# A hybrid decoder block on eight cores: the last q pieces by token tile, attention moved ahead, W_o cast in DRAM, a second residual buffer

## The chip, the cores and the metric

The kernel runs on one Trainium2 chip, on all eight NeuronCores. Each core computes one of the eight sequences of the batch with the same program; the cores exchange nothing. The metric is the device time of the slowest core in microseconds, as the median of several runs.

Engines: PE is TensorE (matmuls), DVE is VectorE, ACT is ScalarE, POOL is GpSimd, SP is SyncE. SP and POOL each issue DMAs in the order of their own queue; a DMA that casts f32 to bf16 is issued by POOL, a transposing DMA by SP.

## The reference

One decoder block over x (8 x 2048 x 2048, f32), cut to what matters:

```python
xn = rms_norm(x, g_pre_mix)
q, k, v, u = split(xn @ w_in)            # 1024, 256, 256, 1024 columns
q, k = rotary(q), rotary(k)
attn = window_attention(q, k, v, sinks)  # 16 heads of 64, 4 kv heads, window 128
y = s5_ssm(u)                            # 64 groups, 64 complex states each
z = gelu(y)
ssm = z * sigmoid(z @ w_glu + b_glu)
mix = concat[rms_norm(attn), rms_norm(ssm)] @ w_o
h = x + rms_norm(mix, g_post_mix)
out = h + rms_norm(swiglu(rms_norm(h, g_pre_ffn)), g_post_ffn)   # hidden width 5632
```

## The kernel before, in words

A sequence is cut into 16 token tiles of 128. Matmuls run in bf16. The stages, with the lines of the code:

1. **Input (604 to 790).** `xnorm` normalizes each token tile and transposes it on TensorE into `xnT` (features on partitions, all 2048 tokens). `proj_u` makes u, which goes to DRAM in the layout of the SSM.
2. **SSM (716 to 921).** `prep` makes the operators of 4 pairs of groups, `ssm_pair` runs one of 32 pairs: tables of sine and cosine (`ssm_tab`, on ScalarE and GpSimd), matmuls, a scan on VectorE, matmuls again. After each fourth pair eight stores write z of that block to DRAM.
3. **v, k and q (796 to 837).** `load_h` loads 256 columns of `w_in` into one of two buffers `wh`; `proj_h` runs over the 16 token tiles with 16 matmuls of 256 columns each. k and the four q pieces go through `rope` (ScalarE copy, VectorE and GpSimd products, a sum) and a transposing DMA into `kT` or `qT`. These matmuls fill TensorE beside the SSM. The order is v, k, q piece 0, 1, 2, 3, each over all tokens.
4. **z and GLU (924 to 965).** `zconv` reads z back, turns it on TensorE and applies GELU into `zT`. `glu` runs over 4 token blocks of 512 and 8 output blocks of 128: 8 matmuls, tanh on ScalarE, product on VectorE into `M1`, a square, and a matmul with ones that sums the squares. `M1` lies in the upper half of `xnT`, so it can be written only where no q piece has to read any more. One `sgb` and, in turn, the PSUM bank in place take the tanh; there are two `sqb`.
5. **Attention (973 to 1019).** Per token tile four steps (one kv head each): 4 score matmuls, maximum on VectorE, exp on ScalarE, two selects for the mask on GpSimd, a transposing DMA of `Pb` into `PT`, 8 value matmuls. At the end of the tile the result is normalized and transposed back into `qT`.
6. **Output projection (1022 to 1065).** `oproj(tt)` loads a tile of x into `xr`, makes four quarters of 512 columns with 16 matmuls each in two PSUM banks in turn, takes squares on ScalarE and evicts into `Ab` on VectorE. Then the residual add `xr = Ab * r + xr`, a store to `hscr`, the second norm into `hn` and a transposing DMA into `hnT`. `load_wo` brings `w_o` in 16 halves, cast from f32 in the load.
7. **Feed-forward (1068 to 1254).** Gate and up products in the seven-product form on 2 x 2 blocks (`unit`), the down projection (`down`), twice for 1024 tokens each.

**What sets the order.** Nothing is written out by hand. Every operation is recorded in `Prog` with what it reads and writes, and `schedule` builds one fixed order per engine and queue from estimated durations (`cost`, and `dur` and `nb` for DMAs) and from the priority `P.prio` that was in force (the lower the earlier). At run time every engine and queue follows its list strictly and waits on semaphores. The priorities around the change: SSM pairs 10 to 41; v 200, k 210, q pieces 220 to 250; `zconv` 215; `w_glu` loads 255; attention tiles 0 and 1 (`LOOK = 2`) 400 and 410; `glu` 405; then for each tt attention(tt + 2) at 510 + 10 tt and oproj(tt) at 515 + 10 tt.

Of the kernel before, what the change touches and what calls it, by code (L numbers as in the profile page):

```python
# [16 lines left out]
BASE = 17408  # L17
# [53 lines left out]
class Prog:  # L71
# [180 lines left out]
    def dma(self, out, in_, q="sync", rk=(), wk=(), cast=False, **kw):  # L252
# [9 lines left out]
        op.dur = (1.5 if tr else 0.6) if q == "sync" else 1.0  # L262
        op.nb = nb / (200.0 if tr else 250.0) / 1000.0
# [5 lines left out]
    def schedule(self):  # L269
# [18 lines left out]
        while left:  # L288
# [39 lines left out]
            if op.dma:  # L328
                if e == "sync":
# [6 lines left out]
                    op.fin = hw_free + 1.9  # L336
# [117 lines left out]
NT = 16  # L454
# [21 lines left out]
LOOK = 2  # L476


def build_nc():
    nc = bass.Bass("TRN2", target_bir_lowering=False)  # L480
# [38 lines left out]
    with ExitStack() as st:  # L519
# [16 lines left out]
        wh = [sb("wh", WSO + 8 * KB * i, [128, 16, 256], BF16) for i in range(2)]  # L536
# [3 lines left out]
        gat = sb("gat", CO, [128, 1024], F32)  # L540
# [252 lines left out]
        qr = [sb("qr", RK + 6144 + 512 * i, [128, 256], BF16) for i in range(4)]  # L793
        nh_ = [0]

        def load_h(segs, rk=()):
            w = wh[nh_[0] % 2]
# [7 lines left out]
        def rope(bk, tt):  # L805
            rr, rA, rB = rbuf[tt % 2]
# [7 lines left out]

        def proj_h(kind, w, i0=0):
            for tt in range(NT):
                tsl = slice(tt * 128, (tt + 1) * 128)
                bk = bank3()
                with P.group():
                    for c in range(16):  # L820
                        T.matmul(ps[:, bk, 0:256], lhsT=xnT[:, c, tsl], rhs=w[:, c, :], start=(c == 0), stop=(c == 15))
                _, rA, rB = rbuf[tt % 2]
                qb = qr[tt % 4]
                if kind == "v":
                    A.activation(out=v1[:, tt + 1, :, 0:64], in_=ps[:, bk, 0:256].rearrange("p (a b) -> p a b", a=4),
                                 func=AF.Copy)
                    continue
                rope(bk, tt)
                if kind == "k":
                    G.tensor_tensor(out=qb[:, :], in0=rA[:, :], in1=rB[:, :], op=ALU.add)  # L830
                    P.dma(kT[:, :, 128 + tt * 128:256 + tt * 128], qb[:, :], transpose=True)
                else:
                    E_ = G if i0 < 4 else V
                    E_.tensor_tensor(out=qb[:, :].rearrange("p (i b d) -> p b i d", b=2, d=64),
# [542 lines left out]
```

How the kernel before makes its waits and increments, by code:

```python
            def run(eng, e):  # L417
                for op in self.order[e]:
                    w = waits[op.idx]
                    att = None
                    if w and e != "tensor":
                        att = w[0]
                        w = w[1:]
                    for s, v in w:
                        eng.wait_ge(sems[s], v)
                    if op.load is not None:
                        eng.preload_act_table_set(SET_NAME[op.load])
                    inst = None
                    for (m, a, kw) in op.calls:
                        inst = getattr(eng, m)(*a, **kw)
                        if att is not None:
                            inst._wait_ge(sems[att[0]], att[1])
                            att = None
                    if op.dma:
                        inst.then_inc(sems[op.sem], 16)
                    elif op.signal:
                        inst.then_inc(sems[e], 1)
                if e == "sync":
                    for d in self.last_dmas:
                        eng.wait_ge(sems[d.sem], d.val)
```

## Time and profile before

| | |
|---|---|
| Runs | 2657.54, 2652.28, 2652.74 us; median 2652.74 |
| The profiled execution's own time | 2650.95 us |
| Its span, slowest core (core 7) | 2649.4 us |
| Spans of the eight cores | 2625.9 to 2649.4 us |
| Busy over the span | TensorE 93%, VectorE 57%, ScalarE 32%, GpSimd 23% |
| Chain that ended last | TensorE 73%, DMA 10%, VectorE 8% |
| DMA by queue | GpSimd's 159.46 MB, 45.9% of the 16 engines' span; SyncE's 170.77 MB, 25.0% |

The profile is one execution on the slowest core. A span runs from the first to the last instruction. The shares are means over stages that differ, so the table by stage is the one to read first. `L430` is the one line of the helper that emits every instruction, so lines don't tell operations apart: go by tile names. A row of a timeline gives start and duration in us, engine, operation, output and input, shapes and count; in brackets the idle time before it and what ended it. The granted clock is given as a share of 2.4 GHz: 1.00 is 2.4, 0.50 is 1.2.

### The profile page before, as it was taken

How to read it: one execution, taken by the hardware profiler on the slowest of the kernel's cores; microseconds unless marked ns; L12 is line 12 of the kernel's file. 1: busy time of each engine (PE TensorE's matmuls, PEld its weight loads, DVE VectorE, ACT ScalarE, POOL GpSimd, SP SyncE). 2: the span in 40 equal slices, each digit the busy share in tenths (PEclk: the TensorE clock that was granted, in tenths of full speed). 3: DMA queues.
4: the chain of work that ended last, by engine and by line, in shares of the span. 5: the costliest groups of instructions: out<-in, count | busy, mean ns of one | idle time of the engine just before them, and what ended most of it. 6: DMA issues, size and time to landing. Idle time of an engine off the chain costs nothing.

```text
span 2649.4 us, 33798 instructions; the slowest of 8 cores (2625.9 to 2649.4 us)
## 1 busy us (share of the span) xinstructions
PE 2456.3 (93%) x12896; PEld 1203.4 (45%) x12896; DVE 1519.0 (57%) x2354; ACT 852.1 (32%) x1654; POOL 609.3 (23%) x696
## 2 busy tenths in 40 slices
PE   3789999777898889999999999999999999999998
PEld 1435668533443334444444444444444444444443
DVE  6636773446776767777777510006788878710003
ACT  6644453354565543222322100003222232200002
POOL 4224777623343301010101111100101010111112
PEclk8889999987998899999999999999999999999999
DMA  8474447844697778766666976649999967685557
GB/s 216 125 116 92 79 87 113 131 74 132 167 199 181 187 150 142 104 86 90 85 91 84 164 135 103 96 72 170 164 174 173 162 81 95 81 127 75 77 99 243
DMA packets 486110, 332.39 MB, mean 125 GB/s; under 512 B 182336, under 2 KB 448960, under 8 KB 478144
## 3 DMA queue, kind: packets, MB, share of 16 engines
q0 software_dynamic: 258448, 159.46, 45.9%
q1 hardware_dynamic: 227504, 170.77, 25.0%
q8 instruction: 106, 1.74, 0.3%
q14 instruction: 52, 0.43, 0.1%
HBM read 397.21 MB, written 54.53 MB: 171 GB/s over the span
## 4 chain that ended last, share of the span: by engine, by line
PE 73%; DMA 10%; DVE 8%; issue 3%; ACT 3%; POOL 2%; SPq 0%; POOLq 0%; DVEq 0%; ACTq 0%
PE ps L430 73%; DMA raw.139_181<-w_up 2%; DMA raw.137_179<-w_gate 1%; DMA xr.129_171<-x 1%; DMA PT.117_159<-Pb.114_156 1%; DMA hf.225_267<-hscr 1%; DVE M1.2_44 L430 1%; DMA qT.3_45<-qr.83_125 1%; DMA raw.140_182<-w_gate 1%; DVE xs.36_78 L430 1%; DMA PT.117_159<-Pb.115_157 1%; DMA qT.3_45<-qr.84_126 1%; DMA A1T.65_107<-A1.43_85 1%; DVE xr.129_171 L430 1%; DVE TT.49_91 L430 0%
## 5 line engine op out<-in xcount | busy, mean ns | idle before, releaser
L430 DVE TENSOR_TENSOR hf.225_267<-ps,gpo.180_222 128x512 f32<-128x512 f32 x16 | 11.1, 692 | 243.3 <-ACT junk.135_177 L430 233.6
L430 ACT ACTIVATE junk.135_177<-ps 128x512 bf16<-128x512 f32 x48 | 28.6, 596 | 308.2 <-PE ps L430 301.6
L430 PE MATMUL ps<-hnT.134_176,wsm.144_186 128*128 128x512 bf16 x528 | 121.1, 379 | 0.6 <-DVE wsm.144_186 L430 0.6
L430 PE MATMUL ps<-hnT.134_176,wsm.143_185 128*128 128x512 bf16 x528 | 121.1, 379 | 0.0
L430 PE MATMUL ps<-hnT.134_176,wsm.141_183 128*128 128x512 bf16 x528 | 121.1, 379 | 0.0
L430 PE MATMUL ps<-hnT.134_176,wsm.142_184 128*128 128x512 bf16 x528 | 121.1, 379 | 0.0
L430 ACT ACTIVATE ps<-ps 128x512 f32<-128x512 f32 x32 | 18.6, 582 | 294.4 <-DVE ev.166_208 L430 144.1
L430 DVE TENSOR_TENSOR wsm.144_186<-raw.140_182 128x1024 bf16<-128x1024 bf16 x110 | 70.2, 685 | 54.0 <-DMA raw.140_182<-w_gate 51.8
L430 PE MATMUL ps<-wh.8_50,xnT.1_43 128*128 128x256 bf16 x768 | 89.4, 276 | 2.2 <-ACT v1.5_47 L430 2.2
L430 PE MATMUL ps<-wh.9_51,xnT.1_43 128*128 128x256 bf16 x768 | 89.8, 278 | 0.0
L430 POOL DMA_DIRECT2D raw.137_179<-w_gate x22 | 25.2, 1145 | 267.6 <-DVE wsm.142_184 L430 156.4
L430 POOL DMA_DIRECT2D raw.140_182<-w_gate x22 | 25.1, 1141 | 266.8 <-DVE wsm.144_186 L430 192.4
L430 PE MATMUL ps<-Wo.121_163,qT.3_45 128*128 128x512 bf16 x128 | 43.1, 422 | 45.5 <-DVE Ab.130_172 L430 20.4
L430 DVE TENSOR_TENSOR wsm.141_183<-raw.137_179 128x1024 bf16<-128x1024 bf16 x110 | 73.0, 706 | 19.8 <-DMA raw.137_179<-w_gate 19.7
L430 PEld LDWEIGHTS ps<-wh.9_51,xnT.1_43 128*128 128x128 bf16 x768 | 76.1, 100 | 12.0 <-issue 2.0
L430 PEld LDWEIGHTS ps<-wh.8_50,xnT.1_43 128*128 128x128 bf16 x768 | 75.1, 99 | 13.7 <-issue 4.4
L430 POOL DMA_DIRECT2D raw.139_181<-w_up x22 | 25.1, 1143 | 240.5 <-PE ps L430 220.6
L430 PEld LDWEIGHTS ps<-hnT.134_176,wsm.144_186 128*128 128x128 bf16 x528 | 51.5, 98 | 63.3 <-issue 1.4
L430 PEld LDWEIGHTS ps<-hnT.134_176,wsm.143_185 128*128 128x128 bf16 x528 | 51.7, 98 | 62.3
L430 PEld LDWEIGHTS ps<-hnT.134_176,wsm.142_184 128*128 128x128 bf16 x528 | 51.7, 98 | 62.3
L430 PEld LDWEIGHTS ps<-hnT.134_176,wsm.141_183 128*128 128x128 bf16 x528 | 51.7, 98 | 62.3
L430 DVE TENSOR_TENSOR wsm.143_185<-raw.139_181 128x1024 bf16<-128x1024 bf16 x110 | 71.4, 685 | 9.0 <-DMA raw.139_181<-w_up 9.0
(1329 smaller groups left out, 6149.2 us busy)
## 6 DMA issues: line engine op xcount, KB each, us to landing
raw.137_179<-w_gate POOLq DMA_DIRECT2D x22, 1024.0 KB, 9.4
raw.138_180<-w_up POOLq DMA_DIRECT2D x22, 1024.0 KB, 9.2
raw.140_182<-w_gate POOLq DMA_DIRECT2D x22, 1024.0 KB, 12.1
raw.139_181<-w_up POOLq DMA_DIRECT2D x22, 1024.0 KB, 12.8
xr.129_171<-x SPq DMA_DIRECT2D x16, 1024.0 KB, 6.1
hscr<-xr.129_171 SPq DMA_DIRECT2D x16, 1024.0 KB, 4.7
hf.225_267<-ffscr SPq DMA_DIRECT2D x16, 512.0 KB, 8.3
hf.225_267<-hscr SPq DMA_DIRECT2D x16, 512.0 KB, 11.3
```

Source lines behind the costliest of these rows:

```text
L430: inst = getattr(eng, m)(*a, **kw)
```

## The change

- **q pieces 2 and 3 by token tile.** `proj_t` does one piece of one token tile; pieces 0 and 1 run as before, then for each token tile pieces 2 and 3, whose results go into one 512-column buffer `qr2` and one transposing DMA. Their sums are on VectorE as before.
- **Six attention tiles ahead.** `LOOK` is 6: attention 0 to 5 get priorities 239, 249, ... 289, beside the q tiles (240 to 255) and before `glu` (405). The other ten are spread over the first 14 tiles of the output projection.
- **Weights.** `wh` has a third buffer (at `WSO` + 24 KB, where the second half of `w_glu` goes too); the weight loads of v, k and q have priority 59. The halves of `w_glu` are loaded in the other order. `zconv` has priority -300.
- **W_o.** After each fourth SSM pair `cast_wo(k)` copies an eighth of `w_o` from DRAM to DRAM as bf16 (on GpSimd's queue, after that block's z stores); `load_wo` then loads each eighth in one DMA without a cast.
- **Buffers.** Two `xr` in turn; four `sgb` in SBUF (PSUM in place is gone), four `sqb`; `gat` and `hn` change places with them.
- **Memory.** The scratch for DMA descriptors is set to 8192 bytes per partition, half of what it was, and `BASE` falls by 8192, which makes room for the second `xr`.
- **Planner.** Other constants for a DMA's issue time, rate and completion.

```diff
-BASE = 17408
+BASE = 9216
...
-        op.dur = (1.5 if tr else 0.6) if q == "sync" else 1.0
-        op.nb = nb / (200.0 if tr else 250.0) / 1000.0
+        op.dur = (1.2 if tr else 0.57) if q == "sync" else 1.1
+        op.nb = nb / (250.0 if tr else 300.0) / 1000.0
...
-                    op.fin = hw_free + 1.9
+                    op.fin = hw_free + 1.4
...
-LOOK = 2
+LOOK = 6
...
-    nc = bass.Bass("TRN2", target_bir_lowering=False)
+    nc = bass.Bass("TRN2", target_bir_lowering=False, dynamic_dma_scratch_size=8192)
...
-        wh = [sb("wh", WSO + 8 * KB * i, [128, 16, 256], BF16) for i in range(2)]
+        wh = [sb("wh", WSO + 8 * KB * i, [128, 16, 256], BF16) for i in (0, 1, 3)]
...
-        gat = sb("gat", CO, [128, 1024], F32)
+        gat = sb("gat", SO + 48 * KB, [128, 1024], F32)
...
+        qr2 = [sb("qr2", RK + 6144 + 1024 * i, [128, 512], BF16) for i in range(2)]
...
+        def proj_t(kind, w, i0, tt, bk, n):
+            tsl = slice(tt * 128, (tt + 1) * 128)
+            with P.group():
+                for c in range(16):
+                    T.matmul(ps[:, bk, 0:256], lhsT=xnT[:, c, tsl], rhs=w[:, c, :], start=(c == 0), stop=(c == 15))
+            _, rA, rB = rbuf[n % 2]
+            qb = qr[n % 4][:, :] if i0 < 4 else qr2[tt % 2][:, 256 * (n % 2):256 * (n % 2) + 256]
...
+            rope(bk, tt, n)
...
+                if i0 < 4:
+                    P.dma(qT[:, i0:i0 + 2, tsl], qb, transpose=True)
+                elif n % 2:
+                    P.dma(qT[:, 4:8, tsl], qr2[tt % 2][:, :], transpose=True)
...
-        sgb = sb("sgb", SO + 48 * KB, [128, 512], F32)
-        sqb = [sb("sqb", SO + 50 * KB + 1024 * i, [128, 512], BF16) for i in range(2)]
+        sgb = [sb("sgb", c1 + 2944 + 2048 * i, [128, 512], F32) for i in range(4)]
+        sqb = [sb("sqb", CO + 1024 * i, [128, 512], BF16) for i in range(4)]
...
-                    sg, sq = (sgb[:, :], ps[:, bk, :])[n % 2], sqb[n % 2]
+                    sg, sq = sgb[n % 4][:, :], sqb[n % 4]
...
-        xr = sb("xr", SO, [128, 2048], F32)
+        xrs = [sb("xr", o_, [128, 2048], F32) for o_ in (SO, c1 + 2944)]
...
-        hn = sb("hn", SO + 48 * KB, [128, 2048], BF16)
+        hn = sb("hn", CO, [128, 2048], BF16)
...
+        woscr = dscr("woscr", [8, 128, 2, 2048], BF16)
+
+        def cast_wo(k):
+            P.dma(woscr[k], w_o_v[:, 2 * k:2 * k + 2, :], q="gpsimd", rk=[("z", k, j) for j in range(8)], wk=[("wo", k)])
+
         def load_wo(k):
-            for i in range(2):
-                P.dma(Wo[k][:, :, i * 1024:(i + 1) * 1024], w_o_v[:, 2 * k:2 * k + 2, i * 1024:(i + 1) * 1024], q="gpsimd",
-                      rk=[("zr", b) for b in range(8)])
+            P.dma(Wo[k][:, :, :], woscr[k], q="gpsimd", rk=[("wo", k)])
...
+            xr = xrs[tt % 2]
...
+            if q % 4 == 3:
+                P.prio = 60.0 + q
+                cast_wo(q // 4)
...
+        P.prio = 59.0
+        wv = load_h(((1280, 256),), ur)
+        wk_ = load_h(((1024, 256),), ur)
...
+        P.prio = 59.0
+        wq = [load_q(a) for a in (0, 1)]
+        for a in range(2):
             P.prio = 220.0 + 10 * a
-            c0 = 512 * (a // 2) + 128 * (a % 2)
-            proj_h("q", load_h(((c0, 128), (c0 + 256, 128))), 2 * a)
+            proj_h("q", wq[a], 2 * a)
+        P.prio = -300.0
+        zconv()
+        P.prio = 59.0
+        wq = [load_q(a) for a in (2, 3)]
+        for tt in range(NT):
+            P.prio = 240.0 + tt
+            for a in range(2):
+                proj_t("q", wq[a], 4 + 2 * a, tt, (0, 1, 4)[(2 * tt + a) % 3], 2 * tt + a)
         P.prio = 255.0
         wgv = w_glu.rearrange("(c p) n -> p c n", p=128)
-        for i in (1, 0):
+        for i in (0, 1):
...
-            P.prio = 400.0 + APR * tt
+            P.prio = 239.0 + APR * tt
             attention(tt)
...
-            if tt + LOOK < NT:
-                attention(tt + LOOK)
+            for at in range(min(NT, LOOK + (NT - LOOK) * tt // (NT - 2)), min(NT, LOOK + (NT - LOOK) * (tt + 1) // (NT - 2))):
+                attention(at)
```

The call `load_q` loads the same columns as before; the order of some eviction buffers of the feed-forward (`EVO`) changes with `hn`.

## Rows read from the trace of the kernel before

**Rows 1.** The page's first line, the slowest core.

```profile
span 2649.4 us, 33798 instructions; the slowest of 8 cores (2625.9 to 2649.4 us)
```

**Rows 2.** Stages: span, busy us (count) per engine, clock, DMA share, GB/s.

```profile
140.00:190.00 50.00, 43.75 (x209) 19.60 (x210) 11.94 (x23) 19.31 (x42) 9.54 (x11) 0.91 0.98 147
300.00:360.00 60.00, 48.91 (x369) 31.59 (x368) 52.20 (x95) 34.19 (x90) 47.57 (x60) 0.84 0.31 72
440.00:499.00 59.00, 59.00 (x542) 52.71 (x540) 30.25 (x60) 12.72 (x34) 43.76 (x77) 1.00 0.75 96
499.00:604.00 105.00, 71.66 (x361) 32.17 (x360) 52.71 (x85) 54.06 (x82) 29.87 (x39) 0.87 0.58 94
604.00:963.00 359.00, 304.24 (x1743) 138.94 (x1742) 246.65 (x366) 191.16 (x385) 130.71 (x133) 0.89 0.74 177
997.00:2598.00 1601.00, 1598.93 (x7405) 724.10 (x7406) 867.13 (x1371) 334.81 (x630) 159.94 (x171) 1.00 0.74 115
```

**Rows 3.** TensorE timeline (start, us, operation), 833 to 841 and at 963.

```profile
833.76 0.61 PE L430 MATMUL ps<-kT.4_46,qT.3_45 64*128 64x256 bf16 x4
834.30 0.60 PE L430 MATMUL ps<-Wo.121_163,qT.3_45 128*128 128x512 bf16 x2
834.74 0.59 PE L430 MATMUL ps<-Wo.122_164,qT.3_45 128*128 128x512 bf16 x2
...
840.38 0.41 PE L430 MATMUL ps<-v1.5_47,PT.117_159 128*128 128x65 bf16 x8
840.63 0.59 PE L430 MATMUL ps<-Wo.125_167,M1.2_44 128*128 128x512 bf16 x2
...
963.35 1.89 PE L430 MATMUL ps<-xe.145_187,raw.137_179 128*128 128x512 bf16 x8
```

**Rows 4.** TensorE timeline, first matmuls of tiles 5, 8, 13, one gap.

```profile
730.81 0.61 PE L430 MATMUL ps<-Wo.121_163,qT.3_45 128*128 128x512 bf16 x2
...
786.79 0.59 PE L430 MATMUL ps<-Wo.121_163,qT.3_45 128*128 128x512 bf16 x2
...
847.45 1.01 PE L430 MATMUL ps<-Wo.121_163,qT.3_45 128*128 128x512 bf16 x2 [4.03 <-DVE ast.25_67 L430]
...
905.89 0.60 PE L430 MATMUL ps<-Wo.121_163,qT.3_45 128*128 128x512 bf16 x2
```

**Rows 5.** VectorE timeline, 836 to 847.

```profile
836.14 0.15 DVE L430 TENSOR_REDUCE stat.19_61<-stat.19_61 128x1 f32<-128x4 f32 x1
...
843.09 1.22 DVE L430 TENSOR_REDUCE ast.26_68<-ps 128x1 f32<-128x1024 f32 x1 [3.46 <-PE ps L430]
844.23 2.34 DVE L430 SCALAR_TENSOR_TENSOR xr.129_171<-Ab.130_172,stat.19_61,xr.129_171 128x2048 f32<-128x2048 f32 x1
...
846.61 0.69 DVE L430 TENSOR_TENSOR Ab.130_172<-ps,gpm.131_173 128x512 f32<-128x512 f32 x1
```

**Rows 6.** Queue of SyncE, one tile's load.

```profile
832.20 0.57 SPq L430 DMA_DIRECT2D xr.129_171<-x  x1
```

**Rows 7.** DMA issues: count, KB each, median us to landing.

```profile
xr.129_171<-x SPq DMA_DIRECT2D x16, 1024.0 KB, 6.1
...
wglu.109_151<-w_glu POOLq DMA_DIRECT2D x1, 1024.0 KB, 10.4
Wo.121_163<-w_o POOLq DMA_DIRECT2D x2, 512.0 KB, 8.0
...
PT.117_159<-Pb.114_156 SPq DMA_TRANSPOSE x11, 2.9
```

**Rows 8.** Chain that ended last: start, us, transfer.

```profile
171.15 13.96 DMA A1T.65_107<-A1.43_85
...
511.13 24.68 DMA PT.117_159<-Pb.114_156
```

**Rows 9.** TensorE timeline at 536, with the wait.

```profile
535.95 0.60 PE L430 MATMUL ps<-v1.5_47,PT.117_159 128*128 128x65 bf16 x8 [18.21 <-DMA PT.117_159<-Pb.114_156]
```

**Rows 10.** The page, costliest groups: a DMA's issue on GpSimd.

```profile
L430 POOL DMA_DIRECT2D raw.137_179<-w_gate x22 | 25.2, 1145 | 267.6 <-DVE wsm.142_184 L430 156.4
```

More of the change, by code:

```diff
@@ L803, in load_h, with rope @@
             return w
-        def rope(bk, tt):
-            rr, rA, rB = rbuf[tt % 2]
+        def rope(bk, tt, n):
+            rr, rA, rB = rbuf[n % 2]
             A.activation(out=rr[:, :], in_=ps[:, bk, 0:256], func=AF.Copy)
@@ L813, in rope @@
                                 in1=cap(snT, tt * 64 + 32 * t_, [[1024, 128], [0, 4], [1, 32]]), op=ALU.mult)
+        def proj_t(kind, w, i0, tt, bk, n):
[5 more added lines that the diff above has]
+            qb = qr[n % 4][:, :] if i0 < 4 else qr2[tt % 2][:, 256 * (n % 2):256 * (n % 2) + 256]
+            if kind == "v":
+                A.activation(out=v1[:, tt + 1, :, 0:64], in_=ps[:, bk, 0:256].rearrange("p (a b) -> p a b", a=4),
+                             func=AF.Copy)
+                return
+            rope(bk, tt, n)
+            if kind == "k":
+                G.tensor_tensor(out=qb, in0=rA[:, :], in1=rB[:, :], op=ALU.add)
+                P.dma(kT[:, :, 128 + tt * 128:256 + tt * 128], qb, transpose=True)
+            else:
+                E_ = G if i0 < 4 else V
+                E_.tensor_tensor(out=qb.rearrange("p (i b d) -> p b i d", b=2, d=64),
+                                in0=rA[:, :].rearrange("p (b i d) -> p b i d", b=2, d=64),
+                                in1=rB[:, :].rearrange("p (b i d) -> p b i d", b=2, d=64), op=ALU.add)
+                if i0 < 4:
+                    P.dma(qT[:, i0:i0 + 2, tsl], qb, transpose=True)
+                elif n % 2:
+                    P.dma(qT[:, 4:8, tsl], qr2[tt % 2][:, :], transpose=True)
@@ L815, in proj_h @@
         def proj_h(kind, w, i0=0):
             for tt in range(NT):
[L817 to L834, printed above, removed]
-                                    in0=rA[:, :].rearrange("p (b i d) -> p b i d", b=2, d=64),
-                                    in1=rB[:, :].rearrange("p (b i d) -> p b i d", b=2, d=64), op=ALU.add)
-                    P.dma(qT[:, i0:i0 + 2, tsl], qb[:, :], transpose=True)
+                proj_t(kind, w, i0, tt, bank3(), tt)
@@ L1273, in build_nc, with load_q @@
         ur = [("ur", 1, j) for j in range(8)]
+        P.prio = 59.0
+        wv = load_h(((1280, 256),), ur)
+        wk_ = load_h(((1024, 256),), ur)
         P.prio = 200.0
[L1275 removed]
+        proj_h("v", wv)
         P.prio = 210.0
[L1277 to L1281 removed]
+        proj_h("k", wk_)
+        def load_q(a):
+            c0 = 512 * (a // 2) + 128 * (a % 2)
+            return load_h(((c0, 128), (c0 + 256, 128)))
+        P.prio = 59.0
+        wq = [load_q(a) for a in (0, 1)]
+        for a in range(2):
+            P.prio = 220.0 + 10 * a
+            proj_h("q", wq[a], 2 * a)
[7 more added lines that the diff above has]
+                proj_t("q", wq[a], 4 + 2 * a, tt, (0, 1, 4)[(2 * tt + a) % 3], 2 * tt + a)
         P.prio = 255.0
         wgv = w_glu.rearrange("(c p) n -> p c n", p=128)
[L1284 removed]
+        for i in (0, 1):
             P.dma(wglu[i][:, :, :], wgv[:, 4 * i:4 * i + 4, :], q="gpsimd")
[L1286 to L1288 removed]
+        P.prio = 238.0
         P.dma(gat[:, :], gvecs[4:5, 0:1024].partition_broadcast(128))
```

10 lines of the change are left out of this document (2 added, 8 removed).

## The prediction

> **What bounds the kernel now.** The cores first: every core runs the same program, the slowest spans 2649.4 us [rows 1]. That profiled execution took 2650.95 us, 1.8 below the median of 2652.74, so I work out the saving in the trace and take it off the median. Two medians closer than 0.2% (5 us) a measurement of this kernel can't tell apart.
>
> Then the table by stage. The feed-forward, 1601 us, has TensorE busy for 1599 of them at clock 1.00 [rows 2]: nothing in the change touches its arithmetic, and I take it as fixed. What can move lies before 997 us. From 440 to 499 (the last two q pieces) TensorE is also full. From 499 to 604 (GLU, with two attention tiles) it is busy 71.7 of 105 us, and from 604 to 963 (output projection with the 14 other attention tiles) 304.2 of 359 us, at mean clocks 0.87 and 0.89 [rows 2]. So the second stage is idle for 55 us and runs partly at half clock.
>
> How much is that clock? At full clock a pair of 512-column matmuls starts 0.44 us after the one before (834.30 and 834.74) [rows 3]; the 16 projection tiles have 1024 matmuls, so 225 us. An attention tile has four score groups of 0.54 (833.76 to 834.30) and four value groups of 0.25 (840.38 to 840.63): 3.2 us [rows 3]. Three feed-forward products of 1.9 already run inside the stage [rows 3]. 225 + 14 x 3.2 + 6 = 276 us of full-clock work, against 304 busy: 28 us are lost to the 1.2 GHz level. 55 idle + 28 slow = 83 us are to be had there.
>
> What makes the gaps? The TensorE timeline shows it. Tiles 5 to 8 begin at 730.81 and 786.79: 18.66 us each. Tiles 8 to 13 begin at 786.79 and 905.89: 23.82 us each. In each of the latter TensorE waits some 4.0 us before a tile's second half (847.45), and its first matmuls after the gap last 1.01 instead of 0.59, the half-clock level [rows 4]. On VectorE the sum of squares is ready at 836.14, but the residual add that frees `Ab` runs at 844.23, and the next eviction into `Ab` only at 846.61 [rows 5]. The add reads `xr`, of which there is one: the next load may go out only when the store of the last tile has landed, here at 832.20 [rows 6], and lands 6.1 us later [rows 7], at 838. So the add could not start at 837, and the order has put a score reduction ahead of it (843.09 [rows 5]) that waits for TensorE. One buffer makes this loop: store, load, add.
>
> In the GLU stage the chain names a transfer: the transpose of `Pb` issued at 511.13 lands 24.68 us later [rows 8], and TensorE idles 18.21 us for it at 535.95 [rows 9]. It lies among the `w_o` loads, cast on the way, 8.0 us for half a megabyte [rows 7].
>
> **The change, part by part.**
>
> **Output projection (604 to 963), the large term.** With a second `xr` the load of tile t+1 no longer waits for the store of tile t; the store and the load's 6.1 us [rows 7] leave the loop. Ten attention tiles stay beside 16 projection tiles (before, 14). I price a tile with attention at the 18.66 us that this kernel already shows, and one without at 18.66 - 3.2 = 15.5: 10 x 18.66 + 6 x 15.5 = 280, so **-79 us**. Lower end of the time: TensorE never waits, 225 + 10 x 3.2 + 6 = 263 (-96). Upper end: a tile with attention stays at 23.82 and one without takes 18.66: 350 (-9). I take 280, since the best stretch before had the same single `xr` and still held 18.66. Next late is the single `Ab`: the add (2.34 us [rows 5]) and the row statistics ahead of it must end within the 7 us that two quarter tiles (16 matmuls each) take.
>
> **q pieces, attention and GLU (440 to 604).** TensorE was busy 59 + 71.7 = 131 us. Four tiles of attention come in (two of the six stood here before): 4 x 3.2 = 13, 144 in all. Stalls: `w_glu`'s second half now shares its place with the third weight buffer, which the last q piece reads to the end, so its load (10.4 us [rows 7]) starts only then; an attention tile covers 3 of it: 8 us exposed. The `w_o` loads start then too, but as bf16 without a cast. Uncast transfers of 1 MB land in 6.1, cast ones in 10.4 [rows 7], so I take half of the 18.2 us wait on the transpose, 9. The other idle time stays, 33.3 - 18.2 = 15. 144 + 8 + 9 + 15 = 176 against 164: **+12 us**. Ends: 144 (-20) with no stall; 204 (+40) if the transposes wait as long as before and rope's and attention's small operations, now interleaved in order on GpSimd, add an estimated 18 more, another wait of that size. The last q pieces issue 16 transposes instead of 32 on SP; four attention tiles' 20 transposes move ahead of 604 on the same queue. The rest of GLU's edits (four `sgb` instead of one and a bank in place, four `sqb`) shorten no wait longer than an eviction: 0. The first `sqb` must wait for the last rope table read, which hides under the `w_glu` wait.
>
> **SSM (up to 440).** Eight cast transfers go onto the GpSimd queue, about 1.15 us each to issue by the nearest row, 9 us in all [rows 10]; GpSimd has 12.4 of 60 us free at its busiest, 300 to 360 [rows 2]. Each waits there for eight small stores of its block of z; behind it in the queue stand the next pair's table reductions, for which ScalarE, and then VectorE, wait. Tables exist twice, so a few microseconds are covered; without that cover each cast costs what its stores are late. The weights of v, k and q come earlier, into three buffers. I take 0; ends -6 (half of the 11.1 us that TensorE idles from 300 to 360 [rows 2] comes back) and +20 (two landings of 10 us exposed).
>
> **Halved descriptor ring.** No row shows GpSimd waiting for room in it. 0 if it never fills; if it does, the issue is held for about one landing, 10 us, while the q weights come in. Taken as 0, the 10 are inside the +20.
>
> **The rest.** `w_o`'s loads need casts that landed over 100 us earlier: 0. Moving `gat`, `hn` and the scratch buffers: 0, they replace regions that are dead by then. Feed-forward: 0, between -5 and +5, since other planner costs may reorder it.
>
> Sum: -79 + 12 = -67; 2652.7 - 67 = **2586 us**.
>
> **The rivals.**
>
> **The tile stays chained (0.20).** The planner fixes each engine's order, and the gap is a score reduction standing before the add. If it stands there again, `xr` is early and nothing is won: tiles with attention keep the stage's mean, 359/16 = 22.4, those without take 22.4 - 3.2, about 19: 224 + 114 = 338, -21; with +12, **2644**. For it: the add was late by 6 us after its data had landed. Against: the load's late landing is what the order was planned round.
>
> **TensorE nearly full (0.14).** The projection comes near its 263 and the stage before near 155: -96 - 9 = -105 at best; some 10 us short of that, **2558**. For it: 997 to 2598 shows the same engine at 1599 of 1601 us. Against: attention needs five engines per step.
>
> **Slower: the casts collide with the SSM (0.09).** From 140 to 190 the DMA engines were busy 0.98 [rows 2], and one SSM weight transpose issued at 171.15 stood 13.96 us in the chain [rows 8]; the attention transpose of 2.9 median [rows 7] says what it is worth alone. If each of eight casts delays such a transfer by 11 us, that is +88 and the total +21, **2674**. It decides from 67/8 = 8.4 us exposed per cast; below that the sign stays. Against: the share is 0.31 from 300 to 360, the operators are prepared blocks ahead, and projection matmuls fill TensorE.
>
> The Trainium skill's page "DMA: Bandwidth & Descriptors", section "Issuing engines are not separate DMA queues", speaks for this rival: transfers from any queue run on the same 16 engines and interleave. By that rule a cast moved to another time still takes its share from whatever runs there. The 13.96 us row agrees.
>
> **It hardly works (0.02).** Casts, earlier weights and new order cancel: within 5 us of 2653.
>
> **How the numbers follow.** The forecast has 0.55, with a range of its own of 2555 to 2620 (output projection -92 to -50, the stage before -5 to +17). Faster by over 0.2%: 0.55 + 0.14 + 0.12 of the chained case = 0.81. Within 0.2%: 0.05 of that case and the 0.02 = 0.07. Slower: 0.09 and 0.03 of that case, where the casts cost something too = 0.12. The range takes in the forecast, most of the full case and the chained one to its middle: 2545 to 2644.
>
> **What would show it.** Right: tiles of the projection begin 16 to 19 us apart; the waits on `xr` and the 4.0 us gaps at `Ab` are gone, and with them the half-clock starts; the stage's clock rises above 0.95; TensorE idles some 8 us on `w_glu` after the last q piece; `w_o` loads land in 6 us or less. Wrong: tiles still above 22 us apart; GLU's end after 650; SSM's end (the first matmuls that read z) later by over 20 us; transposes above 10 us in the chain before 400; long GpSimd issues of DMAs.

## The result, and the profile after

The changed kernel took 2641.34 us (median of 20 runs) beside 2657.76 for the kernel before on the same chips (20 runs): ratio 0.9938, 95% interval 0.992 to 0.9956, about 16 us faster. The forecast was 67. Some executions of any of these kernels take some per cent longer at a lower granted clock on one half of the chip; ratios and intervals leave them out. The profiled execution spans 2637.6 us on its slowest core, 11.8 less than [rows 1].

First the table by stage after (columns as in [rows 2]):

```profile
140.00:190.00 50.00, 49.84 (x273) 23.33 (x271) 23.27 (x45) 22.53 (x54) 13.18 (x14) 1.00 0.73 132
190.00:300.00 110.00, 99.27 (x710) 61.07 (x708) 73.28 (x132) 53.68 (x137) 64.42 (x61) 0.88 0.67 118
300.00:360.00 60.00, 46.09 (x352) 30.92 (x351) 44.64 (x76) 28.18 (x76) 39.30 (x53) 0.86 0.78 106
360.00:440.00 80.00, 68.86 (x531) 53.16 (x531) 32.56 (x60) 29.47 (x52) 49.54 (x84) 0.87 0.87 141
440.00:499.00 59.00, 57.44 (x527) 49.50 (x526) 32.63 (x64) 16.92 (x37) 48.38 (x85) 0.97 0.50 78
499.00:604.00 105.00, 74.98 (x551) 45.41 (x549) 56.75 (x105) 56.02 (x90) 50.78 (x73) 0.85 0.60 134
604.00:963.00 359.00, 318.90 (x1821) 146.57 (x1819) 265.83 (x373) 207.55 (x411) 125.53 (x114) 0.96 0.78 177
...
997.00:2598.00 1601.00, 1597.23 (x7390) 723.39 (x7389) 855.95 (x1351) 331.43 (x628) 161.05 (x171) 1.00 0.73 114
```

The feed-forward is as before. From 604 to 963 TensorE is busier (318.90 against 304.24), at clock 0.96 instead of 0.89. But from 300 to 360 the DMA share is 0.78 where [rows 2] has 0.31, and TensorE is busy 46.09 instead of 48.91 us.

Windows at fixed times mix stages that have moved, so I read the edges of the stages off the TensorE timeline of all eight cores; here are medians over the cores, and all that follows uses them:

| | before | after | difference |
|---|---|---|---|
| last q projection matmul | 498.1 | 526.0 | +27.9 |
| last GLU matmul | 598.7 | 642.5 | +43.8 |
| first to last W_o matmul ("the stage") | 352.9 | 293.8 | -59.1 |
| last W_o matmul | 954.5 | 938.4 | -16.1 |
| span | 2640.3 | 2627.7 | -12.6 |

Within the stage TensorE is now idle for 30.7 us (before, 54.0) and busy for 264.2 (300.0), at clock 0.95 (0.91). So the projection won 59 us, and 44 were lost ahead of it. Where? The chain that ended last, 190 to 440 (start, us, transfer):

```profile
343.08 12.76 DMA uring.89_131<-uscr
...
380.76 10.75 DMA kT.4_46<-qr.84_126
...
396.45 6.82 DMA zraw.108_150<-zscr
...
406.25 9.85 DMA zraw.108_150<-zscr
```

Loads of the SSM (`uring`, 64 KB; `zraw`, 512 KB) and a transpose of k stand in the chain with 7 to 13 us each. Before, the chain of this stretch has two transfers of over 8 us, 10.60 and 8.68. And behind the last q piece, the TensorE timeline:

```profile
535.19 1.01 PE L430 MATMUL ps<-kT.4_46,qT.3_45 64*128 64x256 bf16 x4 [3.14 <-ACT ast.26_68 L430]
557.98 0.60 PE L430 MATMUL ps<-v1.5_47,PT.125_167 128*128 128x65 bf16 x8 [21.78 <-DMA PT.125_167<-Pb.124_166]
```

and in the chain the transpose for which it waits:

```profile
532.51 25.33 DMA PT.125_167<-Pb.124_166
```

That is [rows 9] again, 21.78 us instead of 18.21: the transpose of `Pb` is held among the loads that start when the last q piece gives its memory back. The DMA issues (count, KB, median us to landing) show them, and one of the SSM's small loads, which took 1.9 to 3.9 before (three buffers):

```profile
woscr<-w_o POOLq DMA_DIRECT2D x8, 1024.0 KB, 11.9
...
wglu.113_155<-w_glu POOLq DMA_DIRECT2D x1, 1024.0 KB, 10.9
Wo.129_171<-woscr POOLq DMA_DIRECT2D x1, 1024.0 KB, 13.5
Wo.130_172<-woscr POOLq DMA_DIRECT2D x1, 1024.0 KB, 15.9
Wo.131_173<-woscr POOLq DMA_DIRECT2D x1, 1024.0 KB, 17.4
...
Wo.134_176<-woscr POOLq DMA_DIRECT2D x1, 1024.0 KB, 9.2
Wo.135_177<-woscr POOLq DMA_DIRECT2D x1, 1024.0 KB, 5.7
...
KT.72_114<-Kst.53_95 SPq DMA_DIRECT2D x3, 24.0 KB, 10.3
```

The first six `Wo` loads are issued from 529.70 to 548.19; the last two go later, one at a time.

Last, the first matmuls of projection tiles 1, 10 and 13, against [rows 4]:

```profile
671.91 0.61 PE L430 MATMUL ps<-Wo.129_171,qT.3_45 128*128 128x512 bf16 x2
...
823.78 0.59 PE L430 MATMUL ps<-Wo.129_171,qT.3_45 128*128 128x512 bf16 x2
...
872.86 0.60 PE L430 MATMUL ps<-Wo.129_171,qT.3_45 128*128 128x512 bf16 x2
```

Counted from 0, tiles 1 to 12 take 200.95 / 12 = 16.7 us each, where before they stood at 18.66 or 23.82. Tile 0 takes 29 (642.62 to 671.91), as VectorE still finishes GLU in it, and tile 13 takes 32, beside a feed-forward weight load that stands in the chain with 18.66 us.

### The profile page after: what moved, and what is told of

It reads as the page before. It is cut to its first block, busy times and chain, and to the rows that moved or that the text cites. A ratio compares the mean times of both kernels' runs of the same rounds, so it can differ in the third digit from the quotient of the medians.

```text
span 2637.6 us, 33838 instructions; the slowest of 8 cores (2611.4 to 2637.6 us)
## 1 busy us (share of the span) xinstructions
PE 2446.0 (93%) x12896; PEld 1202.8 (46%) x12896; DVE 1521.8 (58%) x2354; ACT 859.5 (33%) x1662; POOL 616.8 (23%) x696
## 4 chain that ended last, share of the span: by engine, by line
PE 77%; DMA 9%; DVE 6%; issue 3%; POOL 2%; ACT 2%; SPq 1%; POOLq 0%; DVEq 0%; ACTq 0%
PE ps L430 77%; DMA ws.6_48<-w_in 1%; DMA PT.125_167<-Pb.124_166 1%; DVE M1.2_44 L430 1%; SPq L430 1%; DMA raw.146_188<-w_gate 1%; DMA hnT.143_185<-hn.142_184 1%; DMA zraw.108_150<-zscr 1%; DMA raw.148_190<-w_up 1%; DMA uring.89_131<-uscr 1%; DVE hn.142_184 L430 0%; DMA raw.147_189<-w_up 0%; DMA kT.4_46<-qr.84_126 0%; DVE TT.50_92 L430 0%; DVE ast.26_68 L430 0%
## 5 line engine op out<-in xcount | busy, mean ns | idle before, releaser
L430 DVE TENSOR_TENSOR wsm.153_195<-raw.149_191 128x1024 bf16<-128x1024 bf16 x110 | 68.5, 685 | 70.8 <-DMA raw.149_191<-w_gate 68.3
L430 DVE TENSOR_TENSOR wsm.152_194<-raw.148_190 128x1024 bf16<-128x1024 bf16 x110 | 69.9, 684 | 31.1 <-DMA raw.148_190<-w_up 31.1
L430 POOL DMA_DIRECT2D raw.148_190<-w_up x22 | 25.2, 1145 | 261.2 <-PE ps L430 125.6
L430 POOL DMA_DIRECT2D raw.147_189<-w_up x22 | 25.3, 1149 | 230.7 <-DVE wsm.150_192 L430 120.4
L430 DVE TENSOR_TENSOR wsm.150_192<-raw.146_188 128x1024 bf16<-128x1024 bf16 x110 | 68.6, 685 | 18.0 <-DMA raw.146_188<-w_gate 17.8
L430 DVE TENSOR_TENSOR wsm.151_193<-raw.147_189 128x1024 bf16<-128x1024 bf16 x110 | 68.6, 684 | 4.3 <-DMA raw.147_189<-w_up 4.2
L430 PE MATMUL ps<-wh.9_51,xnT.1_43 128*128 128x256 bf16 x512 | 67.3, 291 | 0.6 <-ACT rr.79_121 L430 0.6
L430 DVE TENSOR_REDUCE ast.26_68<-ps 128x1 f32<-128x1024 f32 x32 | 39.0, 1219 | 46.9 <-PE ps L430 38.2
L430 PE MATMUL ps<-wh.10_52,xnT.1_43 128*128 128x256 bf16 x512 | 64.2, 283 | 0.0
## 6 DMA issues: line engine op xcount, KB each, us to landing
woscr<-w_o POOLq DMA_DIRECT2D x8, 1024.0 KB, 11.9
```

The lines of the kernel that those rows point to most:

```text
L430: inst = getattr(eng, m)(*a, **kw)
```

## The experiments

All are timed against the kernel before; "ratio" is that, with its interval. The changed kernel's is 0.9938. "Stage" and edges are medians over the cores as above. Every edit gets its own order from the planner, so a run shows the edit together with that order.

**Do the casts delay the SSM?** No cast in DRAM; `load_wo` converts:

```diff
-            P.dma(Wo[k][:, :, :], woscr[k], q="gpsimd", rk=[("wo", k)])
+            P.dma(Wo[k][:, :, :], w_o_v[:, 2 * k:2 * k + 2, :], q="gpsimd")
...
-                cast_wo(q // 4)
```

> The changed kernel without the casts in DRAM: each of the eight W_o loads converts on its way into SBUF, at its new place after the last q piece. Theory (the casts hold the DMA engines and so delay the SSM): TensorE's idle time from 190 to 440 us falls from 35.8 us back to 17 to 22, the DMA share of 190:300 from .67 to .42 to .50, and the last q projection matmul comes at 507 to 513 instead of 527; behind it 16 MB instead of 8 MB are read, which gives 10 to 30 us back, so the whole comes out at -10 to +15 us against the changed kernel. Rival (the earlier weight loads and the planner's new constants delay the SSM): idle time stays at 33 to 38, the last q projection matmul at 525 to 530, and the whole is 10 to 30 us slower.

Ratio 0.9928 (0.9901 to 0.9955). The table by stage of this run:

```profile
190.00:300.00 110.00, 99.77 (x707) 60.72 (x707) 72.83 (x130) 53.35 (x136) 61.71 (x56) 0.88 0.42 83
300.00:360.00 60.00, 54.72 (x431) 36.88 (x430) 49.62 (x95) 32.63 (x89) 44.80 (x61) 0.89 0.46 84
360.00:440.00 80.00, 76.83 (x681) 64.87 (x680) 33.99 (x58) 31.38 (x56) 64.42 (x109) 1.00 0.70 115
```

From 300 to 440 TensorE gets 16.6 us of work more done (54.72 + 76.83 against 46.09 + 68.86); the last q matmul comes at 507.9, 18 us sooner, and the 24 KB `KT` load is back at 1.9 us. The theory holds. GpSimd's queue is not a likely cause: in the changed kernel the eight casts wait for z 6.1 us in all in this stretch, take 0.64 to 0.70 us each to issue, and an issue stands in the chain with 0.06 us. And the 18 us are lost again: the converting loads hold a transpose of `Pb` for 38.11 us at 512.34, and GLU ends at 641.5. The casts move a cost of 18 us from one place to the other; as a pair with the bf16 loads they are worth nothing that can be measured.

The Trainium skill, page "DMA: Bandwidth & Descriptors", section "Issuing engines are not separate DMA queues", says that transfers started by any engine interleave on the same 16 DMA engines. This pair of runs agrees: the casts are on GpSimd's queue, and the `KT` loads that go from 1.9 to 10.3 us are on SyncE's.

**Twice the casts**, the second into a copy that nobody reads (the work is added, the output is the same):

```diff
+        woscr2 = dscr("woscr2", [8, 128, 2, 2048], BF16)
...
+            P.dma(woscr2[k], w_o_v[:, 2 * k:2 * k + 2, :], q="gpsimd", rk=[("z", k, j) for j in range(8)])
```

> The changed kernel with every cast of W_o made twice, the second into a copy in DRAM that nobody reads: 16 casts in place of 8. Theory (each cast costs the SSM about 2.4 us through the DMA engines, 19 us for eight): the last q projection matmul moves from 527 to 540 to 550, and the whole is 12 to 22 us slower. Rival (the casts lie in DMA time that nobody needs, the SSM's delay has another source): the last q projection matmul within 3 us of 527 and the whole within 4 us.

Ratio 1.0083 (1.0052 to 1.0114), 1.45% above the changed kernel, some 38 us; more than foretold. On core 7 the DMA engines are nearly full:

```profile
300.00:360.00 60.00, 54.85 (x470) 39.99 (x470) 41.10 (x73) 30.96 (x82) 39.37 (x45) 0.93 0.89 121
360.00:440.00 80.00, 64.97 (x452) 44.52 (x449) 43.98 (x83) 27.58 (x63) 42.55 (x67) 0.82 1.03 151
```

The last q matmul on that core is at 564.3, 32 us after the 531.9 of the changed kernel's core 7. So the first eight casts cost 18 us and the next eight some 32 to 38. Added transfers at a share near 1 are one reason; but on this core GpSimd also stands 16.1 us ahead of casts that wait for z (4.2 in the changed kernel), and the two were not told apart.

**The casts beside the last q pieces** instead, where the share is 0.50:

```diff
-                    P.dma(qT[:, 4:8, tsl], qr2[tt % 2][:, :], transpose=True)
+                    P.dma(qT[:, 4:8, tsl], qr2[tt % 2][:, :], transpose=True, wk=[("qp", tt)])
...
-            P.dma(woscr[k], w_o_v[:, 2 * k:2 * k + 2, :], q="gpsimd", rk=[("z", k, j) for j in range(8)], wk=[("wo", k)])
+            P.dma(woscr[k], w_o_v[:, 2 * k:2 * k + 2, :], q="gpsimd", rk=[("qp", k)], wk=[("wo", k)])
...
-                cast_wo(q // 4)
...
+            if tt < 8:
+                P.prio = 60.0 + tt
+                cast_wo(tt)
```

> The changed kernel with the eight casts of W_o moved from the SSM to the last q pieces: cast k waits for the transpose of token tile k there, where the DMA engines are at .49. Theory (the casts cost where the SSM's short transfers stand on TensorE's path, and the last q pieces have DMA time to spare): the last q projection matmul comes at 508 to 514 instead of 526 (median of the cores), what follows keeps its length, and the whole is 8 to 18 us faster than the changed kernel. Rival (a cast costs about as much wherever it is put, by the transposes of the q pieces and of the attention that it delays): the last q projection matmul at 520 to 530, the whole within 5 us.

Ratio 1.0101 (1.0063 to 1.0138). The theory falls, and the rival is far exceeded: the SSM ends early (the last matmul that reads z at 411.2 instead of 429.9), but the last q matmul comes at 554.9, 47 us after the 507.9 of the run without casts. The chain, 440 to 600:

```profile
464.04 25.00 DMA qT.3_45<-qr2.86_128
...
492.01 17.67 DMA qT.3_45<-qr2.86_128
...
515.40 25.26 DMA qT.3_45<-qr2.87_129
```

What stands there are DMA transposes of q, one after the other. In the changed kernel they land in 2.3 to 2.5 us (medians), so a low share said nothing of room. But the 47 us are not theirs alone. The edit makes each cast wait for such a transpose, and in GpSimd's fixed order the products of `rope` stand behind the cast, so GpSimd stops too (what waited, for what; us in total, times, the longest; 440 to 560):

```profile
POOL woscr L430 <- DMA qT.3_45<-qr2.86_128: 46.3, 4, 21.1
POOL woscr L430 <- DMA qT.3_45<-qr2.87_129: 17.8, 1, 17.8
```

The chain runs through these issues as well. How the 47 us divide between the slower transposes and GpSimd's waits was not tried, so this run puts no price on a cast beside the q pieces. With the loads spread as well (below):

> The run before this one, with the W_o loads spread over attention tiles 1 to 4 as well. Theory (two independent terms: the casts in the SSM, and the loads that all start when the last q piece ends): the last q projection matmul at 508 to 514, TensorE's idle time in the 32 us behind it about 10 instead of 28, first W_o matmul at 614 to 620 instead of 643, and the whole 14 to 26 us faster than the changed kernel. Rival (the projection's end is set by the chain of attention tiles, so that what is won ahead of it is waited for in it): the first W_o matmul comes as early, but the stage from there to the last grows by 10 us or more, and the whole is under 10 us faster.

Ratio 1.008 (1.0046 to 1.0114): last q matmul 557.2, first W_o matmul 689.3, stage 290.6. The same waits stand in it, and spreading the loads does not help here: TensorE is idle for 22.1 us of the 32 behind the last q matmul, where about 10 was expected.

**What stops TensorE behind the last q piece?** The third weight buffer elsewhere, so that `w_glu` need not wait:

```diff
-        wh = [sb("wh", WSO + 8 * KB * i, [128, 16, 256], BF16) for i in (0, 1, 3)]
+        wh = [sb("wh", o_, [128, 16, 256], BF16) for o_ in (WSO, WSO + 8 * KB, CO + 6144 + 2944)]
...
-            return load_h(((c0, 128), (c0 + 256, 128)))
+            return load_h(((c0, 128), (c0 + 256, 128)), ur)
```

> The changed kernel with its third q weight buffer at another address, so that the second half of w_glu no longer waits for the last q projection. Theory (TensorE stands from 528 to 558 because w_glu, six W_o loads and the attention's transposes all start together when the last q piece ends): with w_glu there by then, GLU's matmuls fill the stretch; its idle time in the 32 us behind the last q matmul falls from about 25 to under 12 us, GLU ends 10 to 20 us sooner than 642.8, and the whole is 8 to 18 us faster. Rival (the six W_o loads alone hold the transposes, and what stands first in TensorE's order is a PV matmul): TensorE stands as before, GLU ends within 5 us of 642.8, the whole within 5 us.

Ratio 0.9942 (0.9916 to 0.9968). Idle time in the 32 us behind the last q matmul falls from 27.8 to 7.0, and GLU ends at 621.3, as the theory has it. But the last W_o matmul is at 938.2, where it was: the stage takes 315, and only 5.0 attention tiles are done ahead of it instead of 5.75. So GLU took the place of attention. At the 12 to 16 us that a tile ahead is worth (41 to 55 us for 3.5 tiles, below), that is some 10 of the 21 us; the rest is not explained.

**The W_o loads spread** over attention tiles 1 to 4:

```diff
-            P.dma(qT[:, :, tsl], anb[:, :], transpose=True)
+            P.dma(qT[:, :, tsl], anb[:, :], transpose=True, wk=[("at", tt)])
...
-            P.dma(Wo[k][:, :, :], woscr[k], q="gpsimd", rk=[("wo", k)])
+            P.dma(Wo[k][:, :, :], woscr[k], q="gpsimd", rk=[("wo", k), ("at", 1 + k // 2)])
```

> The changed kernel with the W_o loads spread: load k waits for the last transpose of attention tile 1 + k/2 (whole number), instead of all eight going when memory comes free. Theory (a queue of 1 MB loads turns a P transpose of about 3 us into one of 25): the first P transposes behind the last q piece land in under 10 us, TensorE's wait of 21.8 us falls below 8, GLU ends 10 to 20 us before 642.8, and the whole is 5 to 15 us faster. Rival (w_glu's second half sets the stretch, or the later loads delay the first projection by what is won): the wait moves to a w_glu or W_o matmul, the first projection starts within 5 us of 642.6, the whole within 5 us.

Ratio 0.9925 (0.9896 to 0.9954). The wait of 21.78 us becomes:

```profile
545.59 0.60 PE L430 MATMUL ps<-v1.5_47,PT.125_167 128*128 128x65 bf16 x8 [3.35 <-DMA PT.125_167<-Pb.124_166]
```

Idle time there 9.8 instead of 27.8, GLU's end 8.5 sooner, the last W_o matmul 6 sooner; in the whole 3 us, which the intervals don't tell from none. The theory is right about the wait and a little high for GLU's end; some of that is given back in the first projection tile, which takes 36.6 us instead of 29.3. With these lines and those of the first run (no casts in DRAM) together:

> The changed kernel without the casts in DRAM, and with the W_o loads, which then convert on their way, spread over attention tiles 1 to 4. Theory (the casts' 18 us in the SSM and the loads' crowd behind the last q piece are independent): the last q projection matmul at 506 to 512 (median of the cores), the first W_o matmul at 615 to 628 instead of 643, and the whole 8 to 20 us faster than the changed kernel. Rival (loads of twice the bytes hold the attention's transposes as long as they last, wherever they are put there): the first W_o matmul within 6 us of 643 and the whole within 6 us.

Ratio 0.9973 (0.9948 to 0.9998), slower than the changed kernel and not faster. The last q matmul (506.2) and the first W_o matmul (625.4) come as the theory has it, but the stage grows to 308: its first tile takes 38.8 instead of 29.3 us. On core 0, where it takes 40.7, TensorE waits in it 12.98 us for a transpose of `Pb`, beside two converting `w_o` loads issued at 622 and 623.

**Whose is the shorter stage?** One residual buffer in the changed kernel:

```diff
-            xr = xrs[tt % 2]
+            xr = xrs[0]
```

> The changed kernel with one residual buffer instead of two. Theory (the forecast's step: the loop store, load, add over the one buffer is what spaced the projection's tiles): the stage from the first to the last W_o matmul grows from 294 us (median of the cores) to 320 to 350, waits on xr of 2 to 4 us stand at the tiles again, and the whole is 20 to 50 us slower than the changed kernel. Rival (the stage is shorter because four more attention tiles are done before it): it stays under 305 us, the whole within 8 us of the changed kernel.

Ratio 1.0005 (0.9981 to 1.0029), stage 316.2: 22 us of the stage and 18 of the whole, a little under the theory's range and far over the rival's. The loop stands in the trace: VectorE waits for the load into `xr` (slowest core, in the stage)

```profile
DVE xr.137_179 L430 <- DMA xr.137_179<-x: 16.5, 8, 3.4
```

or 19.4 us as the median of the cores, and never in the changed kernel. But in the kernel before, which has one buffer too, the same wait is small,

```profile
DVE xr.129_171 L430 <- DMA xr.129_171<-x: 6.7, 4, 1.9
```

5.2 us as the median, in a stage of 353. Then the buffer alone in the kernel before (with the halved ring for its memory):

```diff
-BASE = 17408
+BASE = 9216
...
-    nc = bass.Bass("TRN2", target_bir_lowering=False)
+    nc = bass.Bass("TRN2", target_bir_lowering=False, dynamic_dma_scratch_size=8192)
...
-        xr = sb("xr", SO, [128, 2048], F32)
+        xrs = [sb("xr", o_, [128, 2048], F32) for o_ in (SO, c1 + 2944)]
...
+            xr = xrs[tt % 2]
```

> The kernel before with the second residual buffer, and with the halved ring that makes room for it, and nothing else. Theory: from the first to the last W_o matmul 353 us (median of the cores) become 300 to 325, and the whole is 25 to 50 us faster than before. Rival (the order of work alone shortened the stage): it stays over 340 us, the whole within 8 us of before.

Ratio 1.0147 (1.0114 to 1.0181), stage 386.5: **slower** by 39 us. Most of its tiles are 23 to 26 us apart, and VectorE nowhere waits for the load into `xr`. The chain through one of them:

```profile
848.50 2.35 DVE xr.129_171 L430
...
850.88 2.00 ACT hn.134_176 L430 x2
852.88 1.04 ACT anb.120_162 L430 x2
...
854.42 2.35 DVE hn.134_176 L430
856.77 1.20 DVE ast.26_68 L430 x2
857.97 0.59 DVE Ab.131_173 L430
```

The residual add, the squares on ScalarE and the normalisation stand, in each engine's fixed order, ahead of the score reduction and of the eviction into `Ab` on which TensorE's next half tile waits. That is a loop without the load. With the planner's lines of the change as well:

```diff
-        op.dur = (1.5 if tr else 0.6) if q == "sync" else 1.0
-        op.nb = nb / (200.0 if tr else 250.0) / 1000.0
+        op.dur = (1.2 if tr else 0.57) if q == "sync" else 1.1
+        op.nb = nb / (250.0 if tr else 300.0) / 1000.0
...
-                    op.fin = hw_free + 1.9
+                    op.fin = hw_free + 1.4
```

> The kernel before with the second residual buffer, the halved ring and the planner's new transfer times. Theory (the second buffer alone made the kernel before slower because the order that the planner wrote for it with the old transfer times put the residual add and the normalisation ahead of the attention's maximum on VectorE; with the new times it writes a better one): the stage from the first to the last W_o matmul falls from 387 to 300 to 345 us, and the whole is 5 to 45 us faster than before. Rival (the new times don't bring the order: with two attention tiles ahead any order waits on the chain of VectorE and ScalarE): the stage stays over 370 us, and the whole 20 us or more slower than before.

Ratio 1.0039 (1.0018 to 1.0059), stage 350.5: between theory and rival. The two runs differ only in the planner's constants, so another order takes 36 us of the stage back; the buffer still wins nothing. The other way round, the changed kernel with the same lines undone:

> The changed kernel with the planner's transfer times of the kernel before. Theory (the new transfer times carry part of the gain through the order): the stage from the first to the last W_o matmul 305 to 335 us instead of 294, the whole 8 to 35 us slower than the changed kernel. Rival (the order written by hand, six attention tiles ahead and the second buffer carry it): the stage within 6 us of 294, the whole within 6 us.

Ratio 0.9957 (0.9919 to 0.9994): the stage is 284, not longer, while GLU ends 6 us later. The rival is nearer: the times themselves carry no gain that can be measured. Now the attention ahead:

```diff
-LOOK = 6
+LOOK = 2
```

> The changed kernel with two attention tiles ahead of the projection instead of six. Theory (besides the second buffer, the attention taken out of the projection shortened it): GLU ends 8 to 25 us sooner, the stage from the first to the last W_o matmul grows from 294 us (median of the cores) to 320 to 350, and the whole is 8 to 30 us slower than the changed kernel. Rival (attention costs the same wherever it stands): the stage grows by as much as GLU ends sooner, and the whole is within 6 us.

Ratio 1.0086 (1.0047 to 1.0125). GLU ends 27 us sooner, the stage is 348.8, with two buffers, about as in the kernel before, and the whole is 39 us slower than the changed kernel, more than foretold. The chain goes through the same operations as in the run with the buffer alone (core 1):

```profile
821.00 2.35 DVE xr.138_180 L430
...
823.38 2.00 ACT hn.142_184 L430 x2
825.38 1.01 ACT Pb.122_164 L430
...
826.41 1.22 DVE ast.26_68 L430
827.64 2.26 DVE hn.142_184 L430
...
830.25 0.70 DVE attn.127_169 L430
```

And the fourth corner, `LOOK = 2` and one buffer:

> The changed kernel with two attention tiles ahead and one residual buffer, the fourth corner beside the changed kernel (six, two), the run with one buffer (six, one) and the run with two tiles ahead (two, two). Theory (with two tiles ahead the projection waits on the attention's chain, and the buffer's loop is hidden behind it): the stage from the first to the last W_o matmul is 342 to 358 us (median of the cores) as with two buffers, the whole within 8 us of that run. Rival (the buffer is worth its 22 us in any case): the stage is 366 to 376 us, the whole 15 to 25 us slower than that run.

Ratio 1.0128 (1.0105 to 1.0151), stage 357.1, at the upper end of the theory's; the whole 0.42%, 11 us, above the run with two buffers, between theory and rival, with intervals that overlap. The four corners, with two waits within the stage (us, medians over the cores): VectorE's for the load into `xr`, and TensorE's for the attention's work on VectorE and ScalarE:

| tiles ahead, buffers | last GLU matmul | stage | last W_o matmul | ratio | wait for `xr` | wait for attention |
|---|---|---|---|---|---|---|
| 6, 2 (the change) | 642.5 | 293.8 | 938.4 | 0.9938 | 0 | 6.8 |
| 6, 1 | 641.2 | 316.2 | 957.3 | 1.0005 | 19.4 | 2.9 |
| 2, 2 | 615.5 | 348.8 | 965.1 | 1.0086 | 0 | 38.4 |
| 2, 1 | 615.1 | 357.1 | 971.1 | 1.0128 | 8.8 | 35.5 |
| (before) | 598.7 | 352.9 | 954.5 | 1 | 5.2 | 29.3 |

Attention ahead is worth 41 to 55 us of the stage, for 26 to 27 us of GLU's end. TensorE's wait for the attention's work falls by 32 us with it; the 3.5 tiles that are done earlier have 11 us of matmuls (3.2 each), and the rest is clock and other waits. The buffer is worth 8 us with two tiles ahead and 22 with six, which is close to the wait for `xr` that it takes away, 8.8 and 19.4. With two ahead, about half of the projection tiles are 23 to 26 us long, whatever the buffer.

**More tiles ahead**, eight and ten:

```diff
-LOOK = 6
+LOOK = 8
```

> The changed kernel with eight attention tiles ahead of the projection instead of six. Theory (a tile ahead takes about 13 us out of the projection and costs 6 to 7 where it is put, as from two to six): GLU ends 10 to 16 us later, the stage from the first to the last W_o matmul falls from 294 to 265 to 275 us, and the whole is 8 to 16 us faster than the changed kernel. Rival (at six the projection is no longer held by the attention, and TensorE's own work sets it: a tile moved takes with it only its 4 us of matmuls): the stage falls by 6 to 10 us, GLU ends as much later or more, and the whole is within 5 us or slower.

> The changed kernel with ten attention tiles ahead. Theory (as with eight): the stage falls to 240 to 260 us, GLU ends 20 to 32 us later, and the whole is 14 to 28 us faster than the changed kernel. Rival: the stage falls by 12 to 20 us, GLU ends by more than that later, and the whole is 0 to 15 us slower.

Ratios 1.0005 (0.9974 to 1.0036) and 1.0047 (1.0013 to 1.0082). Both fail the theory, and both are slower than the changed kernel, by 18 and 29 us: only 6.0 tiles are done by the first W_o matmul in either. The rest is piled into the first projection tiles: with ten, the first two take 37 and 49 us on core 3, and most later ones 14 to 17.

```profile
630.86 0.59 PE L430 MATMUL ps<-Wo.129_171,qT.3_45 128*128 128x512 bf16 x2 [1.73 <-ACT sgb.116_158 L430]
...
668.01 0.60 PE L430 MATMUL ps<-Wo.129_171,qT.3_45 128*128 128x512 bf16 x2
...
717.09 0.60 PE L430 MATMUL ps<-Wo.129_171,qT.3_45 128*128 128x512 bf16 x2
```

In these orders no more than six stand beside the q pieces and GLU. Eight tiles with the early `w_glu`:

> The run with the third q weight buffer at another address (w_glu there early, GLU ending 21 us sooner, but five attention tiles ahead of the first W_o matmul and a stage of 315 us), with eight attention tiles ahead. Theory (what it won was lost to the tiles that were no longer ahead): seven to eight tiles stand ahead, the first W_o matmul at 632 to 642 us, the stage at 275 to 290, and the whole 12 to 25 us faster than the changed kernel. Rival (GLU and attention together are held by ScalarE and VectorE, so that attention cannot be done sooner): the last W_o matmul within 6 us of 938 and the whole within 6 us of the changed kernel.

Ratio 0.9975 (0.9948 to 1.0002): 5.0 tiles ahead again, last W_o matmul 938.9. The rival holds, as to the time; which engine holds the attention there was not tried.

**A better version?** Spread loads and the old transfer times together:

> The changed kernel with the W_o loads spread over attention tiles 1 to 4 and the planner's transfer times of the kernel before, the two edits whose profiles were shorter than the changed kernel's (each by about 4 us, median of the cores). Theory (the two add): last W_o matmul at 925 to 931 instead of 938, and the whole 5 to 14 us faster than the changed kernel. Rival (each difference is the scatter of one profile, or a new order takes the one back): the last W_o matmul at 932 or later, the whole within 5 us of the changed kernel.

Ratio 1.0069 (1.0039 to 1.0099), stage 311. Two edits that each cost nothing cost 35 us together. This run differs from the one with spread loads only in the planner's constants, so the loss comes by the order that the planner then writes. No version here beats the changed kernel by more than the intervals.

## Why the prediction was wrong

The direction was right, and the measured time lies in the stated range; but 2586 was forecast, and its 67 us were four times the 16 measured. By its own steps:

- **Output projection, -79.** 280 us were forecast and 293.8 measured; against the 352.9 of the stage before that is -59. The price of a tile was nearly right (18.66 and 15.5, mean 17.5; 16.7 measured in twelve tiles), and two slow tiles, the first and the fourteenth, were overlooked (29 and 32 us). The **reason** failed: "one buffer makes this loop". In the kernel before VectorE waits only 5.2 us in the whole stage for the load into `xr`, while TensorE waits 29.3 us for the attention's work on VectorE and ScalarE. So that the price came out was luck in part. The buffer is worth 8 to 22 us, the 22 only where six tiles are ahead; the attention taken out, which the forecast priced at 3.2 us of TensorE a tile, is worth 41 to 55. An attention tile beside a projection tile costs the turn that VectorE's and ScalarE's orders take around both, more than its matmuls. The rival "the tile stays chained" had named that loop; it gave it 0.20 and did not see that taking attention out opens it. The measured 2641 lies close to its 2644 by accident: it had the stage at 338.
- **SSM, 0.** Measured +18 by the pair of runs with and without casts, at the edge of the +20 allowed: 8 casts at 2.3 us. "The casts collide with the SSM" was right in mechanism, at about a quarter of the 8.4 us a cast from which it had the sign turn. That the share was low (0.31) and the operators prepared ahead was no cover.
- **q pieces, attention and GLU, +12.** Measured +26 (43.8 less the casts' 18): some 10 until the last q matmul, and GLU's stage 16 longer. Of the 10, the 1.75 attention tiles that now stand before that matmul (before, none) have 6 us of matmuls; the rest is open. In GLU's stage the step that failed is "as bf16 without a cast, I take half of the wait, 9": the wait is 21.78 us, since six W_o loads and half of `w_glu` land in 9 to 17 us, not in the 6.1 of a load that goes alone. With the loads spread it fell to 3.35.
- **Halved ring, 0** and **feed-forward, 0**: GpSimd's DMA issues stayed at 0.5 to 1.25 us each, and the end moved by +3.5 against the last W_o matmul. Both right.

Sum measured: 18 + 26 - 59 + 3 = -12 in the profiles. The 55 us between that and -67 are 20 in the projection, 18 in the SSM, 14 in the stretch up to GLU's end and 3 behind.

Of the marks set, "tiles 16 to 19 us apart" was right in the main, and the waits on `xr` are gone. "The stage's clock above 0.95" came out just so (0.96 from 604 to 963, 0.95 from the first to the last W_o matmul). Gaps like the 4.0 us ones remain in the two slow tiles (4.50 us for `Ab`, 4.61 for a score reduction on the slowest core). "W_o loads in 6 us or less" and "8 us idle on `w_glu`" were wrong. Of the signs of being wrong one came: a transpose of above 10 us in the chain before 400 (k's, 10.75 us at 380.76).

## What to carry to other kernels

Price a step that shares a stage by what its removal does to the stage's loop over all engines, not by its time on the busiest one; and before blaming a buffer, follow the loop without it: here the next one, through two engines' fixed orders, was as long or longer. A transfer that is moved costs where it lands, and the share of DMA time doesn't tell how much: ask which short transfers on the path are in flight there, and which engine stands while the transfer waits to be issued. Where a planner writes the order, an edit is measured together with the order that it brings, and that alone moved kernels here by 29 us one way and 38 the other.

## What the runs showed of the hardware

One megabyte lands in 6.1 us as the median of 16 loads that go one at a time [rows 7], and in 5.7 and 5.5 us for the last two `Wo` loads. Six such loads queued within 19 us land in 9 to 17, and a DMA transpose among them takes 25.33 us instead of 3 to 4; among six that convert, which land in 14 to 30, it takes 38.11. Eight casts of 11.9 us cost 18 us beside the SSM's loads, on another queue. Beside the q pieces, where such a cast lands in 17.6 us, transposes that otherwise land in 2.3 to 2.5 take up to 25.26 us.
